# Joints of the mixing and embedding stages: own banks for first slabs, reordered evictions, and a late input tile taken at the ends of two slabs

## What was changed

In `c` the first slab goes to bank 3, so the third does not wait for its eviction. In `at` the first slab is evicted before the forget-gate chain and before the next weight split, and the first logits stand ahead of four taps. In `am` the attended halves of slabs 0 and 1 are computed first, then their convolved halves; on VectorE the weight split of slab 1 stands ahead of the four conved_lo operations and the eviction of mixing slab 27 behind them. In `wo` slabs 0 and 1 take input tiles 0 to 6 first and tile 7 of both at the end. In `ple` the first slab goes to banks 4 and 6.

```diff
--- before.py
+++ after.py
@@ -1951,14 +1951,12 @@
         nc.vector.reciprocal(rstd[:, :], K.std[:, :]).then_inc(S.rstd_ready, 1)
         dve.wait_ge(S.rstd_ready, q + 1 + CREDIT)
 
-    def pe_project(pe, s, v, slot, q=None):
+    def pe_project(pe, s, v, slot, bank=None):
 
         pe.wait_ge(S.raw_read, s + 1 + CREDIT)
         pe.wait_ge(S.evac, v + 1)
         for k in range(8):
-            if q is not None:
-                pe.wait_ge(S.xg_ready, 8 * q + k + 1)
-            last = mm3(pb[slot][:, :], slot, k, xgh[:, k, :], xgl[:, k, :], k == 0, k == 7)
+            last = mm3(pb[slot if bank is None else bank][:, :], slot, k, xgh[:, k, :], xgl[:, k, :], k == 0, k == 7)
         last.then_inc(S.slab_done, 1)
 
 
@@ -2477,10 +2475,13 @@
                                         start=(k == 0 and n == 0), stop=(k == 7 and n == 2))
         last.then_inc(S.fl_ready, 1)
         s0, v0 = K.slab(l, "c"), K.evic(l, "c")
-        pe_project(pe, s0, v0, 0)
+
+        pe_project(pe, s0, v0, 0, 3)
         pe_sum_squares(pe, q)
         pe_project(pe, s0 + 1, v0 + 1, 1)
-        with pe.Fori(1, 4) as i:
+        pe_project(pe, s0 + 2, v0 + 1, 0)
+        pe_project(pe, s0 + 3, v0 + 3, 1)
+        with pe.Fori(2, 4) as i:
             for slot in range(2):
                 pe_project(pe, s0 + 2 * i + slot, v0 + 2 * i + slot, slot)
 
@@ -2577,37 +2578,52 @@
         s3, v3 = K.slab(l, "am"), K.evic(l, "am")
         pe.wait_ge(S.ao_ready, 4 * (l + 1) + CREDIT)
 
-        def am(m, slot, first):
+        def am_attended(m, slot):
             pe.wait_ge(S.raw_read, s3 + m + 1 + CREDIT)
             pe.wait_ge(S.evac, v3 + m + 1)
             for k in range(4):
                 mm3(pb[slot][:, :], slot, k, K.ao_h[:, k, :], K.ao_l[:, k, :], k == 0, k == 3)
-            if first:
-                pe.wait_ge(S.cv_ready, 4 * (l + 1))
+
+        def am_conved(slot):
             for k in range(4):
                 last = mm3(pb[2 + slot][:, :], slot, 4 + k, K.cv_h[:, k, :], K.cv_l[:, k, :], k == 0, k == 3)
             last.then_inc(S.slab_done, 1)
-        am(0, 0, True)
-        am(1, 1, False)
+        am_attended(0, 0)
+        am_attended(1, 1)
+        pe.wait_ge(S.cv_ready, 4 * (l + 1))
+        am_conved(0)
+        am_conved(1)
         with pe.Fori(1, 4) as i:
             for slot in range(2):
-                am(2 * i + slot, slot, False)
+                am_attended(2 * i + slot, slot)
+                am_conved(slot)
 
         s4, v4 = K.slab(l, "wo"), K.evic(l, "wo")
 
-        def wo(m, slot, first):
+        def wo_tile(slot, k):
+            return mm3(pb[slot][:, :], slot, k, K.mg_h[:, k, :], K.mg_l[:, k, :], k == 0, k == 7)
+
+        def wo(m, slot):
             pe.wait_ge(S.raw_read, s4 + m + 1 + CREDIT)
             pe.wait_ge(S.evac, v4 + m + 1)
             for k in range(8):
-                if first:
+                last = wo_tile(slot, k)
+            last.then_inc(S.slab_done, 1)
+
+
+        for m in range(2):
+            pe.wait_ge(S.raw_read, s4 + m + 1 + CREDIT)
+            pe.wait_ge(S.evac, v4 + m + 1)
+            for k in range(7):
+                if m == 0:
                     pe.wait_ge(S.mg_ready, 8 * l + k + 1)
-                last = mm3(pb[slot][:, :], slot, k, K.mg_h[:, k, :], K.mg_l[:, k, :], k == 0, k == 7)
-            last.then_inc(S.slab_done, 1)
-        wo(0, 0, True)
-        wo(1, 1, False)
+                wo_tile(m, k)
+        pe.wait_ge(S.mg_ready, 8 * l + 8)
+        for m in range(2):
+            wo_tile(m, 7).then_inc(S.slab_done, 1)
         with pe.Fori(1, 4) as i:
             for slot in range(2):
-                wo(2 * i + slot, slot, False)
+                wo(2 * i + slot, slot)
 
     def mix_act(act, l):
         q = norm_index(l, 1)
@@ -2754,7 +2770,7 @@
             split_lo(dve, s0 + 2 * i + 2, 0, 1024)
             if first:
                 dve_rstd(dve, q, v0)
-            nc.vector.tensor_tensor(K.glu[:, i, 30:542], pb[0][:, :], rstd[:, :], ALU.mult).then_inc(S.evac, 1)
+            nc.vector.tensor_tensor(K.glu[:, i, 30:542], pb[3 if first else 0][:, :], rstd[:, :], ALU.mult).then_inc(S.evac, 1)
             if i > 1:
                 taps(4)
             split_lo(dve, s0 + 2 * i + 3, 1, 1024)
@@ -2780,18 +2796,10 @@
         hold(dve, S)
         for i in range(1, 4):
             glu(i, False)
-        dve.wait_ge(S.fln_ready, l + 1)
-        chain.link(nc.vector.tensor_tensor(K.fx[R, :], K.fx[R, :], K.fe[R, :], ALU.subtract))
-        chain.link(nc.vector.tensor_tensor_scan(K.fc[R, :], K.onerow[R, :], K.fx[R, :], 0.0, ALU.mult, ALU.add))
-        chain.link(nc.vector.tensor_copy(K.fch[R, :], K.fc[R, :]))
-        nc.vector.tensor_tensor(K.fcl[R, :], K.fc[R, :], K.fch[R, :].bitcast(F32), ALU.subtract).then_inc(S.cm_ready, 1)
-        chain.leave(LAYERS, FCHAIN)
-        hold(dve, S)
 
         s1, v1 = K.slab(l, "at"), K.evic(l, "at")
 
-        def slab_out(t):
-            split_lo(dve, s1 + t + 2, t % 2, 1024)
+        def mixed_out(t):
             kind, i = mixer_slab(t)
             if kind == "q":
                 ins = nc.vector.scalar_tensor_tensor(out=K.qts[i % 2][:, :], in0=pb[t % 2][:, :], scalar=-HEAD_DIM_2 ** -0.5,
@@ -2803,6 +2811,10 @@
                 ins = nc.vector.tensor_tensor(dst, pb[t % 2][:, :], rstd[:, :], ALU.mult)
             ins.then_inc(S.evac, 1)
 
+        def slab_out(t):
+            split_lo(dve, s1 + t + 2, t % 2, 1024)
+            mixed_out(t)
+
         def logits(n):
             w = 128 * (n % 4 + 1)
             j = n // 4 % 2
@@ -2827,13 +2839,23 @@
             nc.vector.tensor_tensor(K.ao_l[:, p, :], pb[7][:, :], K.ao_h[:, p, :].bitcast(F32), ALU.subtract)\
                 .then_inc(S.ao_ready, 1)
 
-        slab_out(0)
+
+        dve.wait_ge(S.slab_done, s1 + 1 + CREDIT)
+        mixed_out(0)
+        dve.wait_ge(S.fln_ready, l + 1)
+        chain.link(nc.vector.tensor_tensor(K.fx[R, :], K.fx[R, :], K.fe[R, :], ALU.subtract))
+        chain.link(nc.vector.tensor_tensor_scan(K.fc[R, :], K.onerow[R, :], K.fx[R, :], 0.0, ALU.mult, ALU.add))
+        chain.link(nc.vector.tensor_copy(K.fch[R, :], K.fc[R, :]))
+        nc.vector.tensor_tensor(K.fcl[R, :], K.fc[R, :], K.fch[R, :].bitcast(F32), ALU.subtract).then_inc(S.cm_ready, 1)
+        chain.leave(LAYERS, FCHAIN)
+        hold(dve, S)
+        split_lo(dve, s1 + 2, 0, 1024)
         taps(4)
         slab_out(1)
         taps(4)
         slab_out(2)
+        logits(0)
         taps(4)
-        logits(0)
         for n in range(STEPS):
             probs(n)
             if n + 1 < STEPS:
@@ -2851,11 +2873,12 @@
                                            in1=K.crstd[:, :], op0=ALU.mult, op1=ALU.mult).then_inc(S.cn_ready, 1)
         attended(3)
         slab_out(26)
+        split_lo(dve, s1 + 29, 1, 1024)
         for t in range(4):
             dve.wait_ge(S.cvh_ready, 4 * l + t + 1)
             nc.vector.tensor_tensor(K.cv_l[:, t, :], K.cy[:, t, :], K.cv_h[:, t, :].bitcast(F32), ALU.subtract)\
                 .then_inc(S.cv_ready, 1)
-        slab_out(27)
+        mixed_out(27)
 
         s3, v3 = K.slab(l, "am"), K.evic(l, "am")
 
@@ -2921,22 +2944,25 @@
         q = norm_index(l, 3)
         s0, v0 = K.slab(l, "ple"), K.evic(l, "ple")
 
-        def tile(m, slot, first):
+        def tile(m, slot, first, freed=None, at=0):
             pe.wait_ge(S.raw_read, s0 + m + 1 + CREDIT)
-            pe.wait_ge(S.evac, v0 + m + 1)
+            pe.wait_ge(S.evac, v0 + m + 1 if freed is None else freed)
             if first:
                 pe.wait_ge(S.pl_ready, l + 1)
             for k in range(2):
-                mm3(pb[2 + slot][:, :], slot, 8 + k, K.p_h[:, k, :], K.p_l[:, k, :], k == 0, k == 1)
+                mm3(pb[at + 2 + slot][:, :], slot, 8 + k, K.p_h[:, k, :], K.p_l[:, k, :], k == 0, k == 1)
             for k in range(8):
                 if first:
                     pe.wait_ge(S.xg_ready, 8 * q + k + 1)
-                last = mm3(pb[slot][:, :], slot, k, xgh[:, k, :], xgl[:, k, :], k == 0, k == 7)
+                last = mm3(pb[at + slot][:, :], slot, k, xgh[:, k, :], xgl[:, k, :], k == 0, k == 7)
             last.then_inc(S.slab_done, 1)
-        tile(0, 0, True)
+
+        tile(0, 0, True, at=4)
         pe_sum_squares(pe, q)
         tile(1, 1, False)
-        with pe.Fori(1, 4) as i:
+        tile(2, 0, False, v0 + 2)
+        tile(3, 1, False)
+        with pe.Fori(2, 4) as i:
             for slot in range(2):
                 tile(2 * i + slot, slot, False)
 
@@ -2985,15 +3011,15 @@
         q = norm_index(l, 3)
         s0, v0 = K.slab(l, "ple"), K.evic(l, "ple")
 
-        def scaled(m, slot):
+        def scaled(m, slot, at=0):
             dve.wait_ge(S.slab_done, s0 + m + 1 + CREDIT)
             dve.wait_ge(S.gu_ready, 8 * l + m + CREDIT)
-            nc.vector.tensor_tensor(K.t1[:, :], pb[slot][:, :], rstd[:, :], ALU.mult).then_inc(S.gt_ready, 1)
-
-        def gated(m, slot):
```

(9 more changed lines are left out.)

## The computation

```python
def conformer_conv(glu_in, conv_w, conv_b, g_conv):
    a = glu_in[..., :CONV_CH] * jax.nn.sigmoid(glu_in[..., CONV_CH:])
    y = lax.conv_general_dilated(
        a, conv_w[:, None, :].astype(a.dtype), window_strides=(1,),
        padding=[(CONV_K - 1, 0)], dimension_numbers=('NWC', 'WIO', 'NWC'),
        feature_group_count=CONV_CH) + conv_b
    return jax.nn.silu(rmsnorm(y, g_conv))

def hybrid_mixer(u, w_in, b_f, w_attn_out, conv_w, conv_b, g_conv, w_conv_out, w_out):
    b, s, _ = u.shape
    z = u @ w_in
    q = z[..., Q0:K0].reshape(b, s, N_HEADS, HEAD_DIM)
    k = z[..., K0:V0].reshape(b, s, N_HEADS, HEAD_DIM)
    v = z[..., V0:F0].reshape(b, s, N_HEADS, HEAD_DIM)
    f_logit = z[..., F0:C0] + b_f
    y_attn = forgetting_attention(q, k, v, f_logit) @ w_attn_out
    y_conv = conformer_conv(z[..., C0:GA0], conv_w, conv_b, g_conv) @ w_conv_out
    merged = jax.nn.sigmoid(z[..., GA0:GC0]) * y_attn + jax.nn.sigmoid(z[..., GC0:]) * y_conv
    return merged @ w_out

    for i in range(DEPTH_2):
        h = h + FFN_RES * swiglu(rmsnorm(h, g_ff1[i]), w_ff1_in[i], w_ff1_out[i])
        h = h + hybrid_mixer(rmsnorm(h, g_mix[i]), w_in[i], b_f[i], w_attn_out[i],
                             conv_w[i], conv_b[i], g_conv[i], w_conv_out[i], w_out[i])
        h = h + FFN_RES * swiglu(rmsnorm(h, g_ff2[i]), w_ff2_in[i], w_ff2_out[i])
        gate = jax.nn.sigmoid(rmsnorm(h, g_ple[i]) @ w_ple_gate[i])
        h = h + gate * (p[i] @ w_ple_proj[i])
    return rmsnorm(h, g_final)
```

## Where the time went without the edit

| | before |
|---|---|
| time, median of 3 runs (range) | 3131.89 us (3130.51 to 3133.43) |
| profiled execution | 3127.13 us, span 3125.2 us |
| TensorE matmul (PE) busy | 3015.8 us, 96% |
| VectorE (DVE) busy | 2101.7 us, 67% |
| ScalarE (ACT) busy | 1421.5 us, 45% |
| GpSimd (POOL) busy | 482.9 us, 15% |
| chain that ended last | PE 84%, DVE 7%, ACT 4%, issue 3% |
| PE waits for merged_lo, both layers | 4.3 us |
| PE waits for conved_lo, both layers | 2.9 us |

### Its profile

The page is one execution under the profiler, slowest core; times in us unless marked ns, Lnnn a source line. Parts: engine busy times, 40 slices in busy tenths (PEclk is TensorE's granted clock), DMA queues, the critical chain, the costliest instruction groups (busy, mean ns, idle before and its releaser), DMA issues.

```text
span 3125.2 us, 51785 instructions
## 1 busy us (share of the span) xinstructions
PE 3015.8 (96%) x19012; PEld 2575.0 (82%) x19012; DVE 2101.7 (67%) x3101; ACT 1421.5 (45%) x2295; POOL 482.9 (15%) x392
## 2 busy tenths in 40 slices
PE   7999999999999999999999999999999999999998
PEld 4788888887799988667789987799887667799986
DVE  5665665446699745876689844888447776798645
ACT  3655555454366523334456622566323334466422
POOL 0213223075700010000200012100110000200012
PEclk9999999999999999999999999999999999999999
DMA  6112021123223222212223223223322112223322
GB/s 248 50 52 60 13 62 43 39 85 111 93 103 107 94 97 79 68 61 68 101 95 106 97 98 109 77 99 107 102 80 81 63 62 78 101 94 107 105 96 76
DMA packets 94911, 270.91 MB, mean 87 GB/s; under 512 B 35440, under 2 KB 36592, under 8 KB 93424
## 3 DMA queue, kind: packets, MB, share of 16 engines
q1 hardware_dynamic: 94016, 267.89, 25.7%
q0 software_dynamic: 320, 1.05, 0.1%
q10 hardware_dynamic: 432, 0.02, 0.0%
HBM read 263.68 MB, written 5.24 MB: 86 GB/s over the span
## 4 chain that ended last, share of the span: by engine, by line
PE 84%; DVE 7%; ACT 4%; issue 3%; SPq 1%; DMA 1%; ACTq 0%; DVEq 0%
PE bank L149 15%; PE bank L150 15%; PE bank L151 15%; PE bank L2027 8%; PE bank L2029 8%; PE bank L2028 8%; PE bank L2523 1%; PE bank L1599 1%; PE bank L2544 1%; ACT weights_hi L137 1%; SPq L665 1%; PE bank L1613 1%; PE bank L1665 1%; DVE weights_lo L142 1%; PE bank L2533 1%
## 5 line engine op out<-in xcount | busy, mean ns | idle before, releaser
L142 DVE TENSOR_TENSOR weights_lo<-weights_raw,weights_hi 128x1024 fp32r<-128x1024 f32 (+2 forms) x258 | 392.9, 1523 | 356.1 <-ACT weights_hi L137 352.0
L137 ACT ACTIVATE weights_hi<-weights_raw 128x1024 fp32r<-128x1024 f32 (+2 forms) x250 | 285.2, 1141 | 463.6 <-PE bank L151 455.6
L149 PE MATMUL bank<-x_hi,weights_hi 128*128 128x512 f32 x832 | 333.4, 401 | 9.2 <-DVE x_lo L1915 2.9
L151 PE MATMUL bank<-x_hi,weights_lo 128*128 128x512 f32 x832 | 325.6, 391 | 0.0
L150 PE MATMUL bank<-x_lo,weights_hi 128*128 128x512 f32 x832 | 325.5, 391 | 0.0
L2027 PE MATMUL bank<-sum_hi,block_hi 128*128 128x256 f32 x960 | 273.3, 285 | 4.4 <-ACT bank L2179 3.5
L149 PE MATMUL bank<-hidden_hi,weights_hi 128*128 128x512 f32 x704 | 273.9, 389 | 0.0
L150 PE MATMUL bank<-hidden_lo,weights_hi 128*128 128x512 f32 x704 | 273.9, 389 | 0.0
L151 PE MATMUL bank<-hidden_hi,weights_lo 128*128 128x512 f32 x704 | 273.9, 389 | 0.0
L2029 PE MATMUL bank<-sum_hi,block_lo 128*128 128x256 f32 x960 | 271.9, 283 | 0.0
L2028 PE MATMUL bank<-sum_lo,block_hi 128*128 128x256 f32 x960 | 271.7, 283 | 0.0
(11 more groups left out here) (454 smaller groups left out, 7524.4 us busy)
## 6 DMA issues: line engine op xcount, KB each, us to landing
raw_pair<-w_ff1in SPq DMA_DIRECT2D x42, 1024.0 KB, 4.9
raw_pair<-w_ff2in SPq DMA_DIRECT2D x42, 1024.0 KB, 4.8
weights_raw<-w_mix SPq DMA_DIRECT2D x72, 512.0 KB, 3.2
weights_raw<-w_ff1out SPq DMA_DIRECT2D x32, 704.0 KB, 4.0
weights_raw<-w_ff2out SPq DMA_DIRECT2D x32, 704.0 KB, 4.0
weights_raw<-w_tail SPq DMA_DIRECT2D x42, 512.0 KB, 3.3
mod_weights<-w_mod SPq DMA_DIRECT2D x6, 2048.0 KB, 16.4
weights_raw<-w_dn SPq DMA_DIRECT2D x24, 512.0 KB, 3.5
```

Of the source, the lines that this page charges most:

```text
L137: nc.scalar.activation(K.wh[:, slot, 0:cols], K.raw[:, slot, 0:cols], ACT.Copy).then_inc(S.wh_ready, 1)
L142: nc.vector.tensor_tensor(K.wl[:, slot, 0:cols], K.raw[:, slot, 0:cols], K.wh[:, slot, 0:cols].bitcast(F32), ALU.subtract).then_inc(S.raw_ ...
L149: nc.tensor.matmul(out, K.wh[:, slot, a:b], xh, start=start, stop=False)
L151: return nc.tensor.matmul(out, K.wl[:, slot, a:b], xh, start=False, stop=stop)
```

## Measured

The kernel needs nearly the same time, 0.17% more.

| | before | after |
|---|---|---|
| median of 22 runs | 3131.15 us | 3137.14 us |
| lowest to highest | 3125.07 to 3135.73 us | 3132.12 to 3142.76 us |
| ratio after to before, 95% interval | | 1.0017 (1.0012 to 1.0023) |
| profiled span | 3125.2 us | 3132.0 us |

The change makes the kernel slower: the ratio says 0.17%, and the medians lie 6.0 us apart. TensorE is busy 3019.3 us after, 3.5 us more, with the same 19012 matmuls.

A forecast was written before the change was run, and what follows sets the result against it. The tensor engine was taken as the limit wherever the change acts, so only its short waits could be won: 3131.9 - 9.3 + 7.3 = 3129.9, put at 3131.0 us for slow matmuls behind the longer gap, range 3120 to 3139.

The forecast's parts named there:

- Own banks, early query eviction, early logits: Convolution, attention and embedding slabs: shorter waits gain 3.8 (embedding), 1.9 (convolution), 1.4 (queries) and 2.2 us (logits), about 9.3 together.
- Merge slabs: Second attended half waits 2.8 us for slab 27's eviction, not 1.5; slab 0 ends late, 3.2 us not caught up.
- Output slabs: Wait of 1.99 us goes, idle of some 4.3 comes; third slab starts about 3.7 us later, 7.3 in two layers.
- The clock: Output slabs: slow matmuls (0.43 us apart) behind the longer gap may do as much or more; likeliest 3131.0, not 3129.9.
- The strongest rival of the forecast: Both gaps in each layer bring several microseconds of half clock: about 3141 us; slower by over 0.2% had chance 0.15.

## Afterwards

### Why the prediction was wrong: the gains came, the losses were almost double

The forecast was a time 1 us under the old one, from 9.3 us gained at three joints, 7.3 lost at two, and about 1 for the clock. The kernel became 6.0 us slower. **The main cause is that two reorderings, in the merge slabs and in the output slabs, add 13.9 us over the two layers, more than the 10.2 that the other joints save. With both undone and the rest kept the kernel took 3119.1 us, 13.4 under the 3132.6 of the old one beside it:** 10.3 from the joints that stay, and 2.9 from output stages that ran at full clock where the old kernel's had half clock.

- *Own banks, early query eviction, early logits: right in the sum, with one term too large.* The forecast was 5.5 us for the convolution and attention stages and 3.8 for the embedding; their lengths fell by 5.3 and 4.9 us. TensorE no longer waits for h (1.9 us a layer) and glu (1.0), and the wait for queries (1.1 us a layer) has become 0.4 for the weight split alone. But the wait for the probabilities went only from 1.25 to 0.60 us a layer, 1.3 us in all where the forecast had 2.2. The waits of these first stages fell by 4.7 us together; that their lengths fell by 5.3, near the forecast, is in part luck. Of the 4.9 us in the embedding 0.7 lie in the closing norm, which was not changed.

- *Merge slabs: mechanism right, size right at full clock.* The forecast said that the second attended half must wait 2.8 us for the eviction of slab 27, that slab 0 then ends late, and that the loop of rounding, merging and sigmoids, with its period near 6 us, carries 3.2 us a layer to the end. The wait was 2.77 us. The stage grew by 3.4 us in the second layer and by 4.9 in the first, where the clock fell behind the wait. With the eviction alone moved ahead of the four conved_lo operations the wait was 0.4 us, the stage grew by only 1.0 us a layer, and the kernel took 3127.9 us instead of 3137.1. With the whole merge joint undone alone it took 3128.9 us.

- *Output slabs: this step failed.* The forecast had the new wait right, 4.3 us (4.41 measured) in place of 1.99. Yet by its sum of 3.7 us a layer the third slab starts only about 0.5 us later than the 3.2 us of the merge joint alone would put it. The exchange of waits alone makes it 2.1 to 2.4 us, and the output stages grew by 2.36 and 3.25 us, 5.6 in two layers where the sum had 0.9. With the output slabs alone put back the kernel took 3132.1 us instead of 3137.1. The forecast does not show how it came to 3.7; the figure is near 3.2 + 4.3 - 2.0 - 1.6 = 3.9, what comes out if the old end of the two slabs is taken from the trace, with 1.6 us of half-clock matmuls in it, and the new end at the full rate. Of these 3.2 us in two layers only 1.1 was put back. With like against like the forecast's own terms give 2 x (3.2 + 4.3 - 2.0) = 11.0 us of loss and a time of 3133.6 us, slower and not faster than the old 3131.9.

- *The clock: under-sized.* Of the remaining 2.9 us between 11.0 and 13.9 about 2.2 are matmuls at half rate, some 27 in these stages against 16 before. The granted clock of the changed kernel, in layer 1 behind the 2.77 us wait and behind the 4.4 us wait, then the same two places in layer 2 (window, its length, busy us of PE, weight loads, VectorE, ScalarE, GpSimd, granted clock, DMA share, GB/s):

```profile
1474.00:1478.20 4.20, 4.20 (x12) 3.27 (x12) 0.00 (x0) 1.91 (x4) 0.00 (x0) 0.59 0.02 4
1536.50:1539.60 3.10, 3.04 (x7) 2.47 (x8) 1.91 (x3) 2.29 (x3) 2.23 (x2) 0.50 0.48 169
2613.00:2616.00 3.00, 2.81 (x12) 2.34 (x13) 0.05 (x1) 2.19 (x4) 0.00 (x0) 1.00 0.00 0
2674.40:2679.60 5.20, 5.20 (x12) 4.12 (x13) 3.38 (x3) 2.28 (x3) 2.68 (x2) 0.50 0.30 101
```

  The same wait of 2.77 us was followed by some 8 matmuls 0.43 us apart in the first layer (8 x 0.2 = 1.6 us lost, the difference of the two merge stages: 4.91 - 3.37 = 1.5) and by none in the second. Behind the 4.4 us it was some 7 and 12 of them, behind the old 2.0 us about 8. The distances of 0.43 and 0.23 us are the two levels, 1.2 and 2.4 GHz.

- *The strongest rival of the forecast,* that half clock in both gaps of each layer would bring 3141, went the right way and too far: the gaps did bring it in three of four places, but in the two output stages the old kernel had had some already.

- *Why the late tile costs:* taking tile 7 of both slabs last hides the wait for it (2.0 us), but slab 0, whose slot the third slab needs, now ends only 0.7 us ahead of slab 1, and behind it stand an addition, a gain, a rounding and a split in series: in the changed trace h at 1531.63, the split from 1534.26, the third slab at 1536.56. With the late tile of slab 0 taken 12 matmuls sooner, and nothing else changed, the wait was 1.70 us instead of 4.41, and the kernel took 3129.1 us. The output stages were then 1.6 and 1.5 us shorter than in the old kernel, nearly all of it clock: at full clock they took 51.40 and 51.67 us with this order and 51.51 and 51.81 with the old one.

- *What stays open:* why the clock falls behind one wait and not behind another equal one. And the medians of 22 runs differ by 6.0 us (3.8 to 7.2 by the ratio's interval), the changed stages only by 3.7. In the profiles 3.1 us more lie ahead of the first layer, in code that the change leaves alone, with a granted clock of 0.90 from 690 to 740 us where the old kernel had 0.97. All six profiles of changed programs show 0.90 to 0.93 there, but there is one profile of the old kernel, so no run here tells whether this is chance or comes with the new program. The medians of the variants are compared with 3137.1; set against the old kernel beside each they lie 1.4 to 2.0 us further below it.

### What to carry to other kernels

Work pulled ahead of a late input must not delay the end of the first slab of a two-slot pipeline: what frees its slot and its bank sets when the third slab starts, and 2 us of hidden wait came back as 4.4. Before an eviction is moved behind other work, ask which later matmul writes that bank; here the place of one eviction carried 6.4 us over two layers, about 1.5 of it half clock behind the wait. When a wait is priced from a trace, compare like with like: if the matmuls behind it run at half clock in the old trace, they belong in both sums or in neither.

### What the runs showed of the hardware

- Half clock follows short waits irregularly. Waits of 1.99 and 2.31 us for the last merged tile were followed by about 1.5 us of loss a layer in the old kernel (granted clock 0.52 and 0.57 in the windows behind them), and waits of 1.99 and 2.27 us in the same order of matmuls by none with both reorderings put back (1.00 in both layers). A wait of 2.77 us cost 1.5 us in one layer and nothing in the other; all six 4.4 us waits in three programs were followed by half clock, the two 1.70 us waits by none.
- The Trainium skill, page "TensorE: Matmul & The Clock Gate", section "The HAM clock gate (the "warmup" mystery)", says that the matmul clock has only two states, and that at the start of one and the same kernel the number of slow matmuls differs from run to run. The traces here agree on the two states (starts 0.43 and 0.23 us apart) and show a like variation behind waits in the middle of a kernel: 0 or 8 slow matmuls behind 2.77 us, some 7 to 12 behind 4.4 us.
- Matmuls of 128x512 started 0.227 us apart in the convolution and output slabs and 0.233 in the merge slabs at full clock, 0.427 at half.
- Some stages with the same instructions repeat to a few hundredths of a microsecond between kernels and chips (the convolution and attention stages took 264.61 to 264.68 us in six profiles), where whole runs spread by 10 us; so a loss of 1 us is read from the stages sooner than from the total. Others do not repeat so well: one feed-forward stage took 343.7 or 344.5 us, the closing norm 17.0 to 17.1 or 17.8, and the part ahead of the first layer 854.9 to 861.4.
